# First attention of a two-block model: where weight casts, weight splits, dense results and the head norm stand among its 24 steps

**Profiler page.** The page is one execution under the profiler, slowest core; times in us unless marked ns, Lnnn a source line. Parts: engine busy times, 40 slices in busy tenths (PEclk is TensorE's granted clock), DMA queues, the critical chain, the costliest instruction groups (busy, mean ns, idle before and its releaser), DMA issues.

```text
span 1603.4 us, 27621 instructions
## 1 busy us (share of the span) xinstructions
PE 1509.8 (94%) x10710; PEld 1385.7 (86%) x10710; DVE 1128.7 (70%) x1590; ACT 728.9 (45%) x835; POOL 277.2 (17%) x306
## 2 busy tenths in 40 slices
PE   7998998999999999999999999989999896699997
PEld 7987886999999999998888888869998795599975
DVE  5556667599999888746676767767774675677743
ACT  4355652544454544544444444444343456244331
POOL 1100000000010111125565654600000100000000
PEclk9999999999999999999999999989999995799999
DMA  7633334366665777787787887854554450335551
GB/s 263 215 146 127 111 130 173 123 218 234 241 242 201 269 242 261 263 310 288 281 309 275 294 279 289 293 192 169 199 187 180 145 184 1 129 134 206 186 184 53
DMA packets 56291, 329.66 MB, mean 206 GB/s; under 512 B 7472, under 2 KB 7520, under 8 KB 24720
## 3 DMA queue, kind: packets, MB, share of 16 engines
q1 hardware_dynamic: 35856, 259.01, 45.5%
q0 software_dynamic: 20352, 69.47, 12.5%
HBM read 294.90 MB, written 33.55 MB: 205 GB/s over the span
## 4 chain that ended last, share of the span: by engine, by line
PE 55%; DVE 18%; DMA 14%; ACT 9%; issue 3%; SPq 0%; DVEq 0%; ACTq 0%
DMA raw<-in_wstream 14%; PE ub L1531 12%; PE ub L1533 12%; PE ub L1532 12%; DVE wl L878 9%; ACT wh L528 6%; PE acc L1531 4%; PE acc L1532 4%; PE acc L1533 4%; PE acc L1724 3%; ACT p_sb L629 1%; DVE s_sb L1050 1%; PE acc L1495 1%; PE acc L1594 1%; DVE esel L1227 0%
## 5 line engine op out<-in xcount | busy, mean ns | idle before, releaser
L878 DVE TENSOR_TENSOR wl<-raw,wh 128x2048 fp32r<-128x2048 f32 x245 | 587.3, 2398 | 330.6 <-ACT wh L528 329.2
L528 ACT CAST wh<-raw 128x2048 fp32r<-128x2048 f32 x245 | 467.6, 1910 | 382.5 <-DMA raw<-in_wstream 290.7
L1531 PE MATMUL ub<-xh,wh 128*128 128x256 f32 x2216 | 624.1, 282 | 5.8 <-DVE wl L878 5.8
L1532 PE MATMUL ub<-xl,wh 128*128 128x256 f32 x2216 | 617.1, 278 | 0.0
L1533 PE MATMUL ub<-xh,wl 128*128 128x256 f32 x2216 | 616.9, 278 | 0.0
L1531 PEld LDWEIGHTS ub<-xh,wh 128*128 128x128 f32 x2216 | 419.1, 189 | 12.7 <-DVE wl L878 6.2
L1533 PEld LDWEIGHTS ub<-xh,wl 128*128 128x128 f32 x2216 | 419.8, 189 | 0.0
L1532 PEld LDWEIGHTS ub<-xl,wh 128*128 128x128 f32 x2216 | 419.4, 189 | 0.1
L1531 PE MATMUL acc<-wh,ah 128*128 128x512 f32 x512 | 199.9, 390 | 1.0 <-issue 0.5
L1533 PE MATMUL acc<-wh,al 128*128 128x512 f32 x512 | 199.3, 389 | 0.0
L1532 PE MATMUL acc<-wl,ah 128*128 128x512 f32 x512 | 199.3, 389 | 0.0
(11 more groups left out here) (309 smaller groups left out, 1615.6 us busy)
## 6 DMA issues: line engine op xcount, KB each, us to landing
raw<-in_wstream SPq DMA_DIRECT2D x245, 1024.0 KB, 4.9
gates<-gst POOLq DMA_DIRECT2D x16, 1024.0 KB, 15.3
gl_in<-gates POOLq DMA_DIRECT2D x64, 256.0 KB, 5.1
hidden<-hid POOLq DMA_DIRECT2D x60, 256.0 KB, 4.6
hid<-hidden POOLq DMA_DIRECT2D x60, 256.0 KB, 5.0
resid<-in_x SPq DMA_DIRECT2D x2, 512.0 KB, 3.9
rb<-in_rel POOLq DMA_DIRECT2D x1, 1024.0 KB, 6.7
wb<-in_ffn_post_g POOLq DMA_DIRECT2D x2, 512.0 KB, 3.7
```

Source lines behind the costliest of these rows:

```text
L528: act.copy(wh[:, slot, :], raw[:, slot % RAW, :]).then_inc(w_high, 1)
L878: v.tensor_tensor(wl[:, slot, :], raw[:, slot % RAW, :], wh[:, slot, :].bitcast(F32), ALU.subtract).then_inc(w_low, 1)
L1531: pe.matmul(dst, sh, mh, start=first, stop=False)
L1532: pe.matmul(dst, sh, ml, start=False, stop=False)
```

**Timings so far.**

| What | Value |
|---|---|
| Time, median of 3 runs | 1606.91 us (1600.84 to 1607.1) |
| Profiled execution, its own time | 1604.93 us |
| Span of its profile | 1603.4 us |
| TensorE busy | 1509.8 us (94%) |
| VectorE busy | 1128.7 us (70%) |
| ScalarE busy | 728.9 us (45%) |
| Mean granted TensorE clock | 0.968 of full |

**Computes.**

```python
xn = rmsnorm(h, norm1_w)
proj = xn @ w_in
qd, kd, vd, qc, kc, vc, gd, gc = jnp.split(proj, IN_SPLITS, axis=-1)
a = probs(qd1, kd1) - lam * probs(qd2, kd2)        # 8 heads, chunk-causal, ALiBi
o_d = rmsnorm(a @ vd, subln_w) * (1.0 - lam_init)  # norm of each head's 128 columns
o_c = softmax(qc @ kc.T * scale + bias) @ vc       # 8 heads, band of chunks
g_d, g_c = sigmoid(gd + b_gate[:D]), sigmoid(gc + b_gate[D:])
merged = g_d * (o_d @ w_branch_diff) + g_c * (o_c @ w_branch_chunk)
h = h + merged @ w_out
...
```

**Patch.** ScalarE's casts go from the odd steps to the even ones, a step earlier for the same chunk, and its gate biases from even to odd steps. VectorE's splits stay in odd steps; its reading of the dense results goes to the even step after, behind the bias and the weights of that step, and the last one behind the loop. The sums of squares of the head norm (16, in steps 18 and 19) are taken head by head in the even steps 4 to 18, and the 16 scalings (in steps 21 and 22) are put in steps 21, 22 and 23 as 4, 8 and 4. TensorE waits for the split of the normed heads by pairs of column tiles in the first unit of the first branch, and no longer for all of them ahead of it.

```diff
--- before.py
+++ after.py
@@ -680,10 +680,10 @@
 
             def gates_beside(n):
 
-                if n % 2 == 1 and n < 22:
-                    ahead(CH["qkc"] + (n + 1) // 2)
-                if n % 2 == 0 and n >= 10:
-                    gate_bias((n - 10) // 2)
+                if n % 2 == 0 and n < 22:
+                    ahead(CH["qkc"] + n // 2 + 1)
+                if n % 2 == 1 and n >= 11:
+                    gate_bias((n - 11) // 2)
 
             def gate_bias(g):
 
@@ -1075,26 +1075,32 @@
 
             def heads_norm(n):
 
-                if n in (18, 19):
-                    tt = n - 18
-                    if tt == 0:
-                        v.wait_ge(at_d, 16)
-                    for h in range(HEADS):
+                if 4 <= n < 20 and n % 2 == 0:
+                    h = (n - 4) // 2
+                    v.wait_ge(at_d, 2 * h + 2)
+                    for tt in range(TT):
                         o = y[:, tt, h * P:h * P + P]
-                        ins = v.tensor_tensor_reduce(junk[:, h * P:h * P + P], o, o, 1.0, 0.0, ALU.mult, ALU.add,
+                        ins = v.tensor_tensor_reduce(junk[:, (2 * h + tt) % 8 * P:(2 * h + tt) % 8 * P + P], o, o,
+                                                     1.0, 0.0, ALU.mult, ALU.add,
                                                      sso[:, tt * 8 + h:tt * 8 + h + 1])
                     link(ins)
                 elif n == 20:
                     link(v.tensor_scalar(so[1][:, :], sso[:, :], 1.0 / P, EPS, ALU.mult, ALU.add))
                     rsqrt(so[2][:, :], so[1][:, :], so[0][:, :], so[3][:, :], so[4][:, :])
                     link(v.tensor_scalar(so[2][:, :], so[2][:, :], 1.0 - LAM_INIT, None, ALU.mult))
-                elif n in (21, 22):
-                    tt = n - 21
-                    for h in range(HEADS):
+                elif n >= 21:
+                    for k in {21: range(0, 4), 22: range(4, 12), 23: range(12, 16)}[n]:
+                        tt, h = k // 8, k % 8
                         o = y[:, tt, h * P:h * P + P]
-                        ins = v.scalar_tensor_tensor(o, o, so[2][:, tt * 8 + h:tt * 8 + h + 1], subw[:, :],
-                                                     ALU.mult, ALU.mult)
-                    ins.then_inc(t_in, 1)
+                        ins = v.scalar_tensor_tensor(o, o, so[2][:, k:k + 1], subw[:, :], ALU.mult, ALU.mult)
+                        if h == 7:
+                            ins.then_inc(t_in, 1)
+
+            def beside_out(c):
+
+                v.wait_ge(c_done, CH["qkc"] + c + 1)
+                dst = qkT[:, 16 + 2 * c:18 + 2 * c, :] if c < 4 else gate[:, 2 * c - 8:2 * c - 6, :]
+                scaled(dst, (UN["qkc"] + c) % 2).then_inc(u_free, 1)
 
             first_bias(0)
             first_bias(1)
@@ -1105,14 +1111,12 @@
                     first_bias(n + 2)
                 if n + 1 < 24:
                     first_weights(n + 1)
-                if n % 2 == 1:
-                    c = (n - 1) // 2
-                    if c < 11:
-                        ahead(CH["qkc"] + c + 1)
-                    v.wait_ge(c_done, CH["qkc"] + c + 1)
-                    dst = qkT[:, 16 + 2 * c:18 + 2 * c, :] if c < 4 else gate[:, 2 * c - 8:2 * c - 6, :]
-                    scaled(dst, (UN["qkc"] + c) % 2).then_inc(u_free, 1)
+                if n % 2 == 1 and n < 22:
+                    ahead(CH["qkc"] + (n + 1) // 2)
+                if n % 2 == 0 and n >= 2:
+                    beside_out((n - 2) // 2)
                 heads_norm(n)
+            beside_out(11)
             transposed(odh, odl, KD)
             v.wait_ge(at_d, 24)
             go_transpose()
@@ -1532,22 +1536,24 @@
                 pe.matmul(dst, sh, ml, start=False, stop=False)
                 return pe.matmul(dst, sl, mh, start=False, stop=last)
 
-            def unit_tile(slot, ubank, t, kt=KD, at=0, sh=xh, sl=xl, fresh=False):
+            def unit_tile(slot, ubank, t, kt=KD, at=0, sh=xh, sl=xl, fresh=False, pieces=False):
                 for k in range(kt):
                     if fresh and t == 0:
                         pe.wait_ge(n_low, nn[0] - KD + k + 1)
+                    if pieces and t == 0 and k % 2 == 0:
+                        pe.wait_ge(t_low, nt[0] - kt // 2 + k // 2 + 1)
                     o = at + (t * kt + k) * P
                     last = three(ub[:, ubank, t * T:t * T + T],
                                  (wh[:, slot, o:o + P], wl[:, slot, o:o + P]),
                                  (sh[:, k, :], sl[:, k, :]), k == 0, k == kt - 1)
                 return last
 
-            def unit(slot, u, ubank, kt=KD, at=0, sh=xh, sl=xl, tiles=2, fresh=False):
+            def unit(slot, u, ubank, kt=KD, at=0, sh=xh, sl=xl, tiles=2, fresh=False, pieces=False):
 
                 if u is not None:
                     pe.wait_ge(u_free, u + 1)
                 for t in range(tiles):
-                    last = unit_tile(slot, ubank, t, kt, at, sh, sl, fresh)
+                    last = unit_tile(slot, ubank, t, kt, at, sh, sl, fresh, pieces)
                 return last
 
             def unit_chunk(c, cmod, u, umod, tiles=2, fresh=False):
@@ -1663,12 +1669,11 @@
                       p_sb, pT, v1, lambda n: n < 16, beside=gates_beside)
             pe.wait_ge(at_b, 24)
             transpose(y, KD)
-            pe.wait_ge(t_low, nt[0])
 
             for u in range(4):
                 pe.wait_ge(w_low, CH["bd"] + u + 1)
                 n = UN["bd"] + u
-                unit((CH["bd"] + u) % RING, n, n % 2, sh=odh, sl=odl).then_inc(c_done, 1)
+                unit((CH["bd"] + u) % RING, n, n % 2, sh=odh, sl=odl, pieces=u == 0).then_inc(c_done, 1)
                 if u == 0:
                     transpose(oc[:, :, :, :].rearrange("p a b c -> p a (b c)"), 4)
             pe.wait_ge(t_low, nt[0])
```

**Effect.** Change in run time: -1.2%.

The kernel after takes 1586.3 us (median of 4 runs, 1584.51 to 1587.9) against 1605.64 us for the kernel before (median of 4 runs): a ratio of 0.9876, 95% interval 0.9851 to 0.99, 19.3 us faster. The forecast was 12.5 us and 1594.5 us, with a range that began at 1588. It was built on the 1606.91 us of three runs of the kernel before; with the fourth run that median is 1605.64 us.

The account below looks back on a forecast made before the run. TensorE was taken to bound the first attention but for small waits; 8.3 us (pairs) + 4 (end) + 1 (clock) = 13.3 us, less 0.8 for new waits, left 12.5 us: 1594.5 us, range 1588 to 1602.

Parts of the forecast that it names:

- the main cause it named: First attention, differential steps: VectorE idles 2.07 us a pair for ScalarE's cast; bias and weights queue behind, TensorE's transpose waits 1.04 us.
- the early cast would wait for its ring slot without harm: Differential steps: the cast waits until TensorE finishes the slot's old chunk, yet ends about when VectorE's split is due.
- the end of the attention: End of the steps: spreading the sums and waiting by pairs win back 4 of 5.4 us of TensorE's idle time.
- 1 us of its clock: Beside the end's gaps TensorE's clock falls to 0.87 and 0.81, worth at most 1.5 and 1.7 us; 1 us counted.
- 0.8 us for new waits: Taken off the 13.3 us sum for short new waits on the later casts and results, leaving 12.5 us.
- The reason given for the end: End of the steps: TensorE idles 1.5, 2.05 and 1.9 us as head norm crowds VectorE and branch awaits four splits.
- The other term, the wait per pair: Differential steps of the first attention: about eight pairs save 1.04 us of TensorE's idle time each, 8.3 us.
- The feared side: Cast waiting for its slot holds up ScalarE; TensorE waits 2 us in twelve pairs: about 1620 us; slower chance 0.04.

**Why the prediction missed its range, though the main cause it named held.**

**The main cause of the gain was named.** In the kernel before, ScalarE cast each weight chunk just when VectorE came to split it. VectorE waited 2.07 us in each pair of steps, and with it waited the bias and the weights of the next steps, for which TensorE stood still. Casting a step earlier, with nothing else moved but the gate biases, took a pair of steps from 9.17 to 7.90 us and the kernel from 1604.71 to 1587.9 us. With everything changed but the casts it took 1595.85 us. Of the attention's 16.1 us this edit alone gave 14.6. The prediction said that the early cast would wait for its ring slot without harm; it waits 1.44 us a pair and TensorE doesn't notice.

**The step that failed most was the end of the attention: its term was too small.** The forecast for the end was 4 us of TensorE's idle time won back and 1 us of its clock, less 0.8 us for new waits: 4.2 us. From step 16 to the last matmul of the first branch product 7.0 us were saved. The two stretches of that part (to the first transpose of the heads, and from there), first of the kernel before, then of the kernel after (length, then TensorE's busy time; the granted clock stands before the last two figures):

```profile
172.40:209.00 36.60, 33.04 (x263) 30.33 (x264) 25.77 (x101) 20.84 (x59) 0.00 (x0) 0.95 0.32 115
209.00:237.20 28.20, 26.31 (x218) 26.08 (x218) 15.27 (x14) 16.70 (x16) 0.00 (x0) 0.94 0.32 113
```

```profile
164.10:196.00 31.90, 31.22 (x264) 28.73 (x263) 21.13 (x76) 21.14 (x58) 0.00 (x0) 1.00 0.38 132
196.00:221.90 25.90, 25.41 (x218) 25.03 (x218) 14.57 (x13) 16.60 (x16) 0.00 (x0) 1.00 0.33 117
```

TensorE's idle time fell from 5.45 to 1.17 us, 4.3 us with all new waits counted, where 4 less 0.8 were forecast: the new waits came to 0.3 us. Its busy time fell from 59.35 to 56.63 us, 2.7 us, for the same products at a granted clock of 1.00 and no longer 0.95 and 0.94. Taken as what the clock gave back, an estimate, these 2.7 us stand against the 1 us (of at most 3.2) in the forecast, which missed most; the clock stayed at 1.00 there in both traces of after. In the second trace of before the split between idle and clock is another (6.76 us idle, 57.74 us busy), with nearly the same sum.

**The reason given for the end was wrong too.** The prediction put the gaps there down to the head norm crowding VectorE, to be cured by spreading the sums. With the norm put back in two steps the kernel took 1585.66 us, as fast as with it spread, and TensorE was busy for all of 171 to 189 us. With only the casts moved, and the norm as crowded as before, TensorE's two waits for VectorE's reciprocals (2.9 us) went as well. With only the casts put back, the norm spread and the dense results read later, the part from step 16 to the first transpose of the heads took 33.6 us where it took 36.6 before and 31.9 after. So the crowd hurt only beside the late casts, for which VectorE waited 26.5 us in the attention. Having TensorE wait for the splits by pairs was worth 1.4 us at the end of the branch.

**The other term, the wait per pair, was too small by a fifth.** The prediction took TensorE's idle time of 1.04 us from the row of the transpose, and 8.1 us as what TensorE needs for a pair. Measured, the pair lost 1.26 us, and TensorE needs 7.91. The idle time is counted from the modelled end of the output ahead (a row of two matmuls, 0.38 us long); without the wait the transpose starts 0.22 us after that output's start, so the overlap is lost too. By starts, the transpose came 1.42 us behind the output before and 0.22 us after: 1.20 us, and from the transpose to the scores behind it are 0.06 us less (131.31 - 130.94 before, 128.28 - 127.97 after). The Trainium skill, "TensorE: Matmul & The Clock Gate", section "Step-by-step: what each phase is for", says that the drain of one matmul overlaps the fill of the next; the trace agrees with its 0.22 us from start to start of rows that last 0.38 us. The Trainium skill, "Perfetto Trace Analysis", section "Tensor Engine Instruction (MATMUL, LD_WEIGHTS)", calls the end time in TensorE's profile an estimate; no run here shows the true end. Of the eight such waits that were counted, seven went; the first, 1.1 us at the start of the attention, stayed. Through steps 0 to 15 the change saved 77.5 - 68.4 = 9.1 us where 8.3 were forecast.

**About 3 us of the 19.3 lie outside the attention, and are open.** The attention and its branch became 142.3 - 126.2 = 16.1 us shorter in the first traces, where 12.5 us were forecast, and 15.9 us in the second ones. All the rest of the program was 3.3 us shorter in the first pair of traces (spans of 1603.4 and 1584.0 us) and 1.4 us longer in the second (1602.1 and 1587.6 us), so a gain of 3 us there is not shown. The stage of the value products took 347.6 us in the first trace of after and 349.7 in that of before, but 350.4 in second traces of both, and 347.6 to 355.2 over eight traces with the same instructions there. Only the stages between the branch and the query products were shorter both times, by 1.1 us in the first traces (41.0 + 28.1 to 40.6 + 27.4 us from the last branch matmul on) and 1.3 in the second; the kernel with the wait for all splits put back, which also starts them earlier, had 41.3 + 28.0. What part of this belongs to the change is open. Of the 8.2 us between the forecast time and the measured one, 1.3 are the median of before, which was lower with the fourth run. The range began at 1588 because it left too little room on this side for two terms read too small at once.

**The feared side didn't come.** The prediction's way to be slower, an early cast that holds up ScalarE's copies while it waits for its ring slot, would have shown as more and longer waits of TensorE; it waits 1.1 us in all for the weights of the softmax (p_sb) where it waited 8.4.

**What to carry to other kernels.**

When a helper engine with one queue waits for a third engine, price everything that stands behind that wait: two microseconds of VectorE's idle time in every pair of steps cost TensorE 1.26 us of each 9.17 here, and moving the producer one step earlier (14.6 us) was worth more than all the rest of the change without it (7.6 us). The gains of such edits didn't add here (16.1 us together), so test each of them alone and each of them undone; the spread norm looked like the cure of the last steps and was worth nothing once the casts were early. Read the cost of a wait on TensorE from start to start of the operations on either side of it, not from the idle time in the row.

**What the runs showed of the hardware.**

A gap of TensorE doesn't bring down the granted clock each time, and not at the same place in each execution. In one trace of before, the mean was 0.87 over a stretch of 11.56 us in which TensorE idled 1.51 us, and 0.81 over 9 us behind a stretch of 13.23 us in which it idled 3.94. In the other trace it was 1.00 in the first of these places and 0.57 over a later stretch of 4 us, where TensorE had idled 9.23 - 5.70 = 3.53 us in the 9.23 us ahead. These are means between the levels 1.2 and 2.4 GHz. With TensorE's wait for all splits put back it idled 2.57 us in 10.24 and the clock stayed at 1.00. And the value products, which the streamed weights feed, vary by 7.6 us over eight traces with identical instructions, more than the 1.4 us that waiting by pairs gained: a difference of that size between two profiles has to be looked for by stage before it is put down to an edit.
